# Retention outputs: group norm's small sums and inverse root on GpSimd, its scaling on ScalarE one step later, decayed queries on VectorE from PSUM

### Which function is being tuned?

```python
rq = apply_rope(rq.reshape(b, tl, N_HEADS_RET, HEAD_DIM), cos, sin)
...
def step(R, xs):
    q_c, k_c, v_c = xs
    o = jnp.einsum('bhik,bhkv->bhiv', q_c * xi[..., None], R)      # decayed queries times the state
    R = g_chunk * R + jnp.einsum('bhjk,bhjv->bhkv', k_c * zeta[..., None], v_c)
    return R, o
...
def head_group_norm(t, g):
    mu = jnp.mean(t, axis=-1, keepdims=True)
    var = jnp.mean(jnp.square(t - mu), axis=-1, keepdims=True)
    return (t - mu) * lax.rsqrt(var + NORM_EPS) * g.astype(jnp.float32)
...
o_ret = head_group_norm(r_f + r_b, ret_norm_g) * jax.nn.silu(rg.reshape(b, tl, N_HEADS_RET, HEAD_DIM))
```

### What was edited?

Four things move. VectorE no longer makes mean and variance (three operations on 128x4) nor the normalized rows (four on 128x128). GpSimd makes them as six operations on 128x4, with the inverse root as a power of -0.5, where ScalarE had a logarithm and an exponential. ScalarE scales and shifts the rows with an Identity activation, in step n+3 in place of n+2. The two products of the queries with the decays go from GpSimd, which read the copy in SBUF, to VectorE, which reads PSUM bank 4; TensorE may write that bank again only when they are done. GpSimd's last product of a block (`ry`) goes to step n+3 as well.

```diff
@@ -256,6 +256,7 @@
         sc1 = SB(top, "sc1", [128, 8, 4], F32)
         sc2 = SB(top, "sc2", [128, 8, 2], F32)
         fss = [SB(top, "fss%d" % i, [128, 4], F32) for i in range(2)]
+        mhalf = SB(top, "mhalf", [128, 4], F32)
 
 
         yT = SB(top, "yT", [128, 8, 2048], BF16)
@@ -268,7 +269,7 @@
         esB = contextlib.ExitStack()
         flat = hT[:].rearrange("p k x -> p (k x)")
         adw = [flat[:, i * 8192:(i + 1) * 8192].bitcast(F32).rearrange("p (k x) -> p k x", x=512) for i in range(4)]
-        cv = SB(esB, "cv", [128, 16], F32); mhalf = SB(esB, "mhalf", [128, 4], F32)
+        cv = SB(esB, "cv", [128, 16], F32)
         lmf = yT[:, 6:8, :].rearrange("p a x -> p (a x)")[:, 0:14 * 256].bitcast(F32)
         xts = [SB(esB, "xt%d" % i, [128, DM], F32) for i in range(NXT)]
         nsq = [SB(esB, "nsq%d" % i, [128, DM], BF16) for i in range(2)]
@@ -1238,6 +1239,7 @@
             c0 = outs[n] - OWN0
             if n >= 1:
                 pe.wait_ge(*r_kq.at(p, n - 1))
+                pe.wait_ge(*r_q01.at(p, n - 1))
             else:
                 pe.wait_ge(*r_S0.at(p, OWN1 - 1))
             pe.wait_ge(*r_qt.at(p, n))
@@ -1747,6 +1749,14 @@
                 if 0 <= n < NO:
                     act.wait_ge(*r_tr.at(p, n))
                     act.copy(kqT[n % 2][:].rearrange("p a g x -> p (a g x)"), bank16(4)[:, :]).then_inc(*r_kq.up((p, n)))
+                n = i - 3
+                if 0 <= n < NO:
+                    st = rst[n % 2]
+                    act.wait_ge(*r_rs.at(p, n))
+                    for g in range(4):
+                        m = act.activation(of[n % 2][:, g, :], of[n % 2][:, g, :], AF.Identity, bias=st[:, 1, g:g + 1], scale=st[:, 3, g:g + 1])
+                    m.then_inc(*r_xn.up((p, n)))
+                n = i - 1
                 if i < NO:
                     act.wait_ge(*r_z.at(p, i))
                     if i >= 3:
@@ -1762,13 +1772,6 @@
                     o0 = (outs[n] - OWN0) * 128
                     act.copy(yT[:, 4 + 2 * p:6 + 2 * p, o0:o0 + 256].rearrange("p h (j x) -> p j h x", x=128),
                              bank16(7)[:, 0:512].rearrange("p (j h x) -> p j h x", j=2, h=2)).then_inc(*r_yT.up((p, n)))
-                n = i - 2
-                if 0 <= n < NO:
-                    st = rst[n % 2]
-                    act.wait_ge(*r_var.at(p, n))
-                    act.activation(st[:, 3, :], st[:, 1, :], AF.Ln, bias=EPS).then_inc(*r_rs.up(("ln", p, n)))
-                    act.wait_ge(*r_rs.at("ln", p, n))
-                    act.activation(st[:, 3, :], st[:, 3, :], AF.Exp, scale=-0.5).then_inc(*r_rs.up((p, n)))
                 n = i - 1
                 if 0 <= n < NO and outs[n] - 1 >= OWN0:
                     act_S1b(act, p, n, outs[n] - 1)
@@ -2301,26 +2304,19 @@
                     dve.tensor_reduce(st[:, 1, :], osq).then_inc(*r_sum.up((p, n)))
                 n = i - 1
                 if 0 <= n < NO:
+                    dve.wait_ge(*r_kq.at(p, n))
+                    dve.wait_ge(*rc_dve.at("arow"))
+                    for d in range(2):
+                        m = dve.tensor_tensor(q01[n % 2][:, d, :, :].rearrange("p (j h) x -> p j h x", j=2), bank16(4)[:, 512:1024].rearrange("p (j h x) -> p j h x", j=2, h=2),
+                                              arow[:, d, 2 * p:2 * p + 2, :].unsqueeze(1).to_broadcast([128, 2, 2, 128]), ALU.mult)
+                    m.then_inc(*r_q01.up((p, n)))
+                n = i - 1
+                if 0 <= n < NO:
                     dve.wait_ge(*r_qk.at(p, n))
                     if p == 0 and n == 0:
                         dve.wait_ge(*rc_dve.at("Dsum"))
                     dve.tensor_tensor(qkm[:].rearrange("p (j h) x -> p j h x", j=2), banks[6][:, :].rearrange("p (j h x) -> p j h x", j=2, h=2),
                                       Dsum[:, 2 * p:2 * p + 2, :].unsqueeze(1).to_broadcast([128, 2, 2, 128]), ALU.mult).then_inc(*r_qkm.up((p, n)))
-                n = i - 2
-                if 0 <= n < NO:
-                    dve.wait_ge(*r_sum.at(p, n))
-                    dve.tensor_scalar(st[:, 0, :], st[:, 0, :], 1.0 / HD, None, ALU.mult).then_inc(*r_var.up(("mean", p, n)))
-                    dve.wait_ge(*r_var.at("mean", p, n))
-                    dve.tensor_tensor(st[:, 2, :], st[:, 0, :], st[:, 0, :], ALU.mult).then_inc(*r_var.up(("m2", p, n)))
-                    dve.wait_ge(*r_var.at("m2", p, n))
-                    dve.scalar_tensor_tensor(st[:, 1, :], st[:, 1, :], 1.0 / HD, st[:, 2, :], ALU.mult, ALU.subtract).then_inc(*r_var.up((p, n)))
-                n = i - 2
-                if 0 <= n < NO:
-                    st = rst[n % 2]
-                    dve.wait_ge(*r_rs.at(p, n))
-                    for g in range(4):
-                        m = dve.tensor_scalar(of[n % 2][:, g, :], of[n % 2][:, g, :], st[:, 0, g:g + 1], st[:, 3, g:g + 1], ALU.subtract, ALU.mult)
-                    m.then_inc(*r_xn.up((p, n)))
                 if p and 0 <= i < 4:
                     if i == 0:
                         dve.wait_ge(*r_v.at(1, NS - 1))
@@ -2586,30 +2582,42 @@
             c0 = outs[i] - OWN0
             pool.tensor_tensor(kd[i % 2][:], kown[:, c0:c0 + 2, :, :], kds[:, 1, p, :, :].unsqueeze(3).to_broadcast([128, 2, 2, 128]), ALU.mult).then_inc(*r_kd1.up((p, i)))
 
+        def pool_roots(pool, p, n):
+            st = rst[n % 2]
+            pool.wait_ge(*r_sum.at(p, n))
+            pool.tensor_scalar(st[:, 2, :], st[:, 0, :], -1.0 / HD, None, ALU.mult).then_inc(*r_var.up(("mean", p, n)))
+            pool.wait_ge(*r_var.at("mean", p, n))
+            pool.tensor_tensor(st[:, 0, :], st[:, 2, :], st[:, 0, :], ALU.mult).then_inc(*r_var.up(("m2", p, n)))
+            pool.wait_ge(*r_var.at("m2", p, n))
+            pool.tensor_tensor(st[:, 0, :], st[:, 0, :], st[:, 1, :], ALU.add).then_inc(*r_var.up(("dev", p, n)))
+            pool.wait_ge(*r_var.at("dev", p, n))
+            pool.tensor_scalar(st[:, 0, :], st[:, 0, :], 1.0 / HD, EPS, ALU.mult, ALU.add).then_inc(*r_var.up((p, n)))
+            pool.wait_ge(*r_var.at(p, n))
+            pool.tensor_tensor(st[:, 3, :], st[:, 0, :], mhalf[:], ALU.pow).then_inc(*r_rs.up(("rs", p, n)))
+            pool.wait_ge(*r_rs.at("rs", p, n))
+            pool.tensor_tensor(st[:, 1, :], st[:, 2, :], st[:, 3, :], ALU.mult).then_inc(*r_rs.up((p, n)))
+
         def pool_outs(pool, p):
             pool_decayed(pool, p, 0)
             for i in range(NO + 3):
-                n = i - 1
-                if 0 <= n < NO:
-                    pool.wait_ge(*r_kq.at(p, n))
-                    pool.wait_ge(*rc_dve.at("arow"))
-                    for d in range(2):
-                        m = pool.tensor_tensor(q01[n % 2][:, d, :, :].rearrange("p (j h) x -> p j h x", j=2), kqT[n % 2][:, 1, :, :].rearrange("p (j h) x -> p j h x", j=2),
-                                               arow[:, d, 2 * p:2 * p + 2, :].unsqueeze(1).to_broadcast([128, 2, 2, 128]), ALU.mult)
-                    m.then_inc(*r_q01.up((p, n)))
                 if i < NO:
+                    if i:
+                        pool.wait_ge(*r_tr.at(p, i - 1))
                     pool.wait_ge(*r_qrot.at(p, i))
                     r = rts[i % 2]
                     pool.tensor_tensor(qtok[:, :, :, 0:64], r[:, 0], r[:, 1], ALU.subtract)
                     pool.tensor_tensor(qtok[:, :, :, 64:128], r[:, 2], r[:, 3], ALU.add).then_inc(*r_qt.up((p, i)))
-                if i + 1 < NO:
-                    pool_decayed(pool, p, i + 1)
-                n = i - 2
+                n = i - 3
                 if 0 <= n < NO:
                     if n >= 1:
                         pool.wait_ge(*r_yp.at(p, n - 1))
+                    pool.wait_ge(*r_zs.at(p, n))
                     pool.wait_ge(*r_xn.at(p, n))
                     pool.tensor_tensor(ry, of[n % 2], rzs[n % 3][:], ALU.mult).then_inc(*r_y.up((p, n)))
+                if i + 1 < NO:
+                    pool_decayed(pool, p, i + 1)
+                if 0 <= i - 2 < NO:
+                    pool_roots(pool, p, i - 2)
                 if p and i in (2, 4, 6):
                     pool.wait_ge(*r_z.at(p, i - 1))
                     pool_wst(pool, i // 2 - 1)
```

### What does the profiler show before the change?

One profiled execution on the slowest core, in us unless ns is written; L12 is line 12 of the kernel. 1 busy time (PEld: TensorE's weight loads), 2 busy tenths in 40 slices (PEclk: granted clock), 3 DMA queues, 4 the chain that ended last, 5 costly groups with the idle time before them and its releaser, 6 DMA issues. The chain is left out here.

```text
span 1713.0 us, 35678 instructions; the slowest of 8 cores (1703.3 to 1713.0 us)
## 1 busy us (share of the span) xinstructions
PE 1550.3 (91%) x14174; PEld 977.9 (57%) x14174; DVE 1006.4 (59%) x2568; ACT 782.1 (46%) x2199; POOL 614.6 (36%) x843
## 2 busy tenths in 40 slices
PE   6698899999999998998979869867989999999998
PEld 1465576667666766556767758753434444444443
DVE  0583678987898789755765784895443232232212
ACT  0563456675666566443443562474331342342211
POOL 1231454455445443323346767681110120120110
PEclk9799999999999999999999999988999999999999
DMA  9851001000100000236212222252998797796791
GB/s 270 263 143 13 8 8 14 8 2 8 14 8 2 2 8 26 87 97 153 87 27 29 26 25 75 74 69 102 199 204 152 124 124 123 123 121 101 111 110 50
DMA packets 155685, 136.67 MB, mean 80 GB/s; under 512 B 22272, under 2 KB 138624, under 8 KB 155520
## 3 DMA queue, kind: packets, MB, share of 16 engines
q0 software_dynamic: 117808, 55.68, 27.8%
q1 hardware_dynamic: 37712, 78.70, 13.8%
HBM read 181.65 MB, written 8.39 MB: 111 GB/s over the span
## 5 line engine op out<-in xcount | busy, mean ns | idle before, releaser
L138 DVE CAST_PREDICATED yT<-lm,bank 128x256 bf16<-128x256 uint8 (+1 forms) x728 | 281.5, 409 | 120.1 <-PE bank L107 118.1
L107 PE MATMUL bank<-yT,hT 128*128 128x512 bf16 x1408 | 312.8, 383 | 10.2 <-DMA hT<-w_fi 8.2
L107 PEld LDWEIGHTS bank<-yT,hT 128*128 128x128 bf16 x1408 | 137.9, 99 | 178.7 <-issue 20.0
L147 POOL DMA_DIRECT2D hT<-w_fi x88 | 77.9, 890 | 403.1 <-PE bank L107 403.1
L107 PE MATMUL bank<-hT,wqk 128*128 128x512 bf16 (+2 forms) x736 | 199.2, 367 | 0.6 <-DVE kT L132 0.6
L107 PEld LDWEIGHTS bank<-yT,Xs 128*128 128x128 bf16 x1248 | 106.0, 98 | 102.4 <-ACT Xs L116 58.3
L116 ACT CAST Xs<-bank 128x128 bf16<-128x128 f32 x624 | 143.1, 271 | 46.4 <-PE bank L107 41.8
L107 PE MATMUL bank<-yT,Xs 128*128 128x64 bf16 x1248 | 145.7, 195 | 14.9 <-ACT Xs L116 13.6
L113 ACT ACTIVATE sg<-bank 128x512 bf16<-128x512 f32 x88 | 52.4, 597 | 225.6 <-PE bank L107 225.4
L122 DVE TENSOR_TENSOR hT<-bank,sg 128x512 bf16<-128x512 f32 x64 | 44.2, 691 | 170.6 <-PE bank L107 144.0
L107 PE MATMUL bank<-yT,Mn 128*128 128x64 bf16 x1248 | 125.3, 196 | 10.7 <-DVE yT L138 3.4
(11 more groups left out here) (249 smaller groups left out, 3367.4 us busy)
## 6 DMA issues: line engine op xcount, KB each, us to landing
hT<-w_fi POOLq DMA_DIRECT2D x88, 512.0 KB, 9.7
xt<-xs SPq DMA_DIRECT2D x34, 512.0 KB, 8.1
ob<-w_fo SPq DMA_DIRECT2D x22, 512.0 KB, 7.9
hT<-ada_w SPq DMA_DIRECT2D x8, 1024.0 KB, 16.5
kT<-ada_w SPq DMA_DIRECT2D x8, 1024.0 KB, 6.6
vtok<-ada_w SPq DMA_DIRECT2D x8, 1024.0 KB, 6.6
out<-ob SPq DMA_DIRECT2D x16, 512.0 KB, 2.9
wqk<-w_in POOLq DMA_DIRECT2D x16, 256.0 KB, 5.6
```

Of the source, the lines that this page charges most:

```text
L107: return self.carry(self.real.matmul(out, lhsT, rhs, start=start, stop=stop)) if self.real else Nothing()
L138: return self.carry(self.real.copy_predicated(out, mask, data)) if self.real else Nothing()
L147: return self.real.dma_start(out=out, in_=in_)
```

### How long did it take before?

| what | value |
|---|---|
| time, median of 3 (lowest) | 1717.57 us (1715.1) |
| the profiled execution: its time, its span | 1714.57 us, 1713.0 us |
| PE busy over the span | 1550.3 us (91%) |
| DVE busy | 1006.4 us (59%) |
| ACT busy, of it table loads (72 of 1283 ns) | 782.1 us (46%), 92.4 us |
| POOL busy | 614.6 us (36%) |
| 983 to 1005 us (first pass, steady), 22 us: PE, DVE, ACT, POOL busy | 15.82, 20.32, 18.57, 17.28 us |
| 1107 to 1165 us (second pass), 58 us: PE, DVE, ACT, POOL busy | 40.63, 50.54, 38.89, 43.79 us |
| granted TensorE clock in these two stretches, share of full | 1.00, 0.85 |

### What happened to the run time?

New time over old: 1.0065, so slower.

The changed kernel takes 1731.16 us (median; lowest 1726.82) against 1716.58 us before (lowest 1715.1). The ratio of the times is 1.0065, 95% interval 1.0038 to 1.0092: slower by about 11 us. One of the five executions of each kernel was in a slower state of the chip (1850.06 us before, 1906.82 us after) and stands in the medians but not in the ratio.

What follows compares the result with a forecast made beforehand. It took a loop through all engines to bound retention's output steps: 12 us saved there, less about 2 us a pass in drains, net 8 to 9, plus 1 to 2 from the clock, gave 1707 us (1695 to 1719, eight in ten).

Steps and rivals of the forecast that it cites:

- What bounds a step: In retention's 16 output steps, a loop through all engines sets the step: 7.0 us in the first pass, 7.5 in the second.
- What the steps save: Shorter output steps in both retention passes save 7 x 0.5 + 7 x 1.2 = 12 us.
- What the drains give back: The last transposes of a pass wait for scaling and product in their own step, costing about 2 us a pass.
- The clock: Steadier work may lift the clock in the second retention pass a little, saving 1 to 2 us more.
- The trade on VectorE: Per step VectorE swaps 1.37 us of scaling for 1.37 us of query products; its gain is three small operations.
- The strongest slower case: A longer path into `ry` and the power make steps 8.5 us in both passes, about 1727 us.
- What follows is shifted, not changed: The work after the retention passes starts at another time but is otherwise unchanged; no size given.

### Why was the prediction wrong?

The prediction was 1707 us, about 10 us faster; the kernel became 11 us slower (ratio 1.0065, 1.0038 to 1.0092). The main cause is the drain of the second retention pass, the last steps in which the pipeline of blocks runs empty while the output projection begins: from the last copy of output rows to the first gate activation of the feed-forward part it takes 37.2 us in place of 24.4 on core 0, because the scaling of the last blocks now stands behind the feed-forward norm's square in ScalarE's program. With the last two blocks scaled ahead of that square, and everything else of the change kept, the stretch was 25.9 us and the kernel took 1719.16 us (ratio 1.0012, 0.9978 to 1.0046); with the last output projections put ahead of the transposes on TensorE in its place, 25.6 us and 1715.49 us (ratio 0.9992, 0.9953 to 1.0030). With only the norm's half of the change the stretch was 36.7 us, with only the query products moved 25.3 us. Either change of order gives the loss back, within these intervals, but neither makes the kernel faster than before: the gain that was forecast is missing for the further reasons below.

- **What bounds a step: right.** The prediction named a loop of output rows, two ScalarE readings, the copy of the turned pair, four scalings, GpSimd's product, transposes, scores and VectorE's mask, and gave it 7.0 us in the first pass and 7.5 in the second. The trace has 7.24 us per full step of the first pass and 45.93/6 = 7.66 us in the second. The loop is there link by link: in the step from 983.85 us the copy of the rows is followed by the scalings at 985.72, GpSimd's product at 987.45, the transposes at 988.66, the mask at 989.32, the next rows at 990.22 and the next copy at 991.09 us. Which link makes the 0.24 us over the estimate can't be said, as the prediction gave the other links no sizes of their own; the scalings do not, for each took 0.492 us, more than the 0.45 us allowed, but they overlap, and four took 1.65 us, less than 4 x 0.45 = 1.8 us. The Trainium skill, page "ScalarE: Activation LUTs", section "What ACT_TABLE_LOAD costs", gives an activation 186 ns, 93 ns for each per-partition operand and 0.833 ns per element; an estimate by it is 186 + 2 x 93 + 107 = 479 ns, and the trace's 492 ns agrees within 3%.
- **What the steps save: too high.** 12 us were expected from seven steps in each pass. From the first to the seventh output copy, six steps, the passes got 3.3 and 6.6 us shorter, 9.9 us; but the seventh step, in which the pipeline already begins to run empty, got 1.1 and 3.4 us longer, so that seven steps saved 5.4 us.
- **What the drains give back: this step failed.** The prediction let the last transposes of a pass wait for scaling and product in their own step, at about 2 us a pass, so 4 us. Behind the eighth copy the first pass gave back 3.1 us and the second 12.8 us, 15.9 us in all, and 20.4 us with the seventh steps. The sum -5.4 + 15.9 = 10.5 us is what core 0 shows from the first output copy to the first gate activation (224.4 to 234.9 us). The prediction took the drain as the steady step with one more link of some 2 us, and didn't lay the programs of the engines side by side there. In the second pass's drain ScalarE also has the square of the residual rows, which waits for an output projection; the scaling stands behind it, GpSimd's product behind the scaling, the transposes behind the product, and the next projection behind the transposes. So two pieces of work that overlapped came to stand in one ring: TensorE waited 17.0 us for GpSimd's product, in three waits of up to 7.0 us, where it had waited 1.9 us.
- **The clock: wrong way.** One to two us were hoped for from steadier work. From the first to the eighth copy of the second pass the granted clock did go from 0.87 to 0.89, but in the last stretch it fell from 0.86 to 0.75: behind the 7.0 us wait four matmuls of 512 columns took 1.91 us, at 1.2 GHz, in place of 1.03. With the two blocks scaled ahead of the square it was 0.87. Of the 11.3 us that this gave back, 7.8 are waits (13.1 us for the product in the stretch against 5.3 us for ScalarE and the product) and 3.8 are TensorE's own busy time, 21.61 against 17.76 us.
- **The trade on VectorE: even, with a term left out.** The prediction set 1.37 us of scaling against 1.37 us of products and counted the small sums as the gain. The products took 680 ns each, as priced. But the small sums were dear only because GpSimd worked beside them, mostly on the rotated queries and decayed keys that stood behind the products in its program: with the products alone moved to VectorE, the three took 160 to 163 ns each in place of 392 to 677. That run took 1715.09 us (ratio 0.9993, 0.9971 to 1.0016), no difference.
- **The strongest slower case** was steps of 8.5 us in both passes, which gave 1727 us. That the time came out near it is luck: the steps were 7.2 and 7.7 us, and the loss lies in the drain.
- **What follows is shifted, not changed: right.** The feed-forward part takes 519 to 526 us over the cores, 519 to 525 before.

What stays open: of the 20.4 us, the run with ScalarE's order changed tried 11.3. The other 9.1 us, which with the 9.9 us saved leave the kernel no faster than before, are argued from the trace only. In the first pass (4.2 us with its seventh step) TensorE waits 6.2 us before its last transposes where it waited 4.2, and the granted clock is 0.57 from 1022 to 1030 us, around them. In the seventh step of the second pass (3.4 us) it waits 3.9 us for GpSimd's product where it waited 1.5. And with ScalarE's order changed the last stretch still takes 1.5 us more than before.

### What carries over to other kernels?

When a piece of work goes to another engine one step later, write down the order of every engine in the last steps too, with what the next stage has put there: an engine works through its program in order, so the piece waits for whatever waits ahead of it, and a steady step says nothing of that. If a ring of waits shows up in a drain, cut it where it costs nothing: moving the scaling of two blocks on ScalarE, or the output projections on TensorE, gave the loss of 11 us back, within the intervals. And try the halves of a change by themselves: the norm's half alone, which leaves GpSimd with the query products and the small sums, cost 2.6% (2.0 to 3.1), and the queries' half alone nothing.

### What did the runs show of the hardware?

- VectorE's small operations pay for GpSimd's big ones. In the kernel before, 29 of the 48 operations on 128x4 had a GpSimd operation on SBUF beside them: they ended with it and took 0.40 us to 1.79 us, the longest behind two in a row. The other 19, and all 48 of the kernel with the query products moved, took 0.15 to 0.17 us. VectorE's sums of 128x512 (`TENSOR_REDUCE`) took 675 to 685 ns whether GpSimd worked or not. The Trainium skill, page "SBUF — State Buffer", section "SBUF: two separate sides", says that GpSimd and VectorE share one pair of ports, and that a GpSimd operation and a VectorE operation of certain kinds (in a mode that uses its second port, or with two inputs in SBUF) exclude each other: the one that starts first holds the pair to its end. The trace agrees. So moving the products to a PSUM source on VectorE cost VectorE next to nothing: 19.2 us more for 30 recorded products, and 19.0 us less.
- A power on 128x4 took GpSimd 1.04 us each time; its other operations of that size had medians of 0.20 to 0.23 us.
- In the profiled execution of the changed kernel two cores of one die had a granted clock of 0.81 from about 1040 to 1150 us, with TensorE busy without a gap in much of it, and 32 matmuls of 256 columns took 4.37 us there against 3.66 us elsewhere; their stretch from the last output copy of the first pass to the first of the second took 93.0 and 96.5 us against 86.4 to 86.8 on the others. The other two cores of the die, at the same time, and core 0 that is used above, took 3.66 us. Whether the change has a part in it isn't shown.
